# Second order of pair sums and turns behind the output tiles, with convolution low parts on GpSimd

**Profiler page.** How to read it: one execution, slowest core, us unless ns; L and a number is a source line. 1 busy time by engine, 2 the same in 40 slices (tenths; PEclk the granted TensorE clock), 3 DMA queues, 4 the chain that set the end, 5 groups by cost and what they waited for, 6 DMA issues and landing times.

```text
span 1303.7 us, 16907 instructions
## 1 busy us (share of the span) xinstructions
PE 1256.6 (96%) x6169; PEld 1056.4 (81%) x6169; DVE 733.3 (56%) x1324; ACT 504.2 (39%) x902; POOL 823.9 (63%) x638
## 2 busy tenths in 40 slices
PE   8989999999998899999699999999999999999997
PEld 7967788888877898887588888888888888888886
DVE  3687999999979888359734334444433430004104
ACT  3376222321348788202433333333333324324422
POOL 2240667896978331027798777777777767668963
PEclk9999999999999999999899999999999999999999
DMA  5240122220011120432022232232123266444343
GB/s 195 70 97 21 49 50 57 72 58 22 12 41 42 29 86 24 147 113 105 33 98 65 97 98 81 82 97 82 49 97 97 81 242 242 145 146 146 145 153 122
DMA packets 82330, 120.16 MB, mean 92 GB/s; under 512 B 4788, under 2 KB 56264, under 8 KB 82248
## 3 DMA queue, kind: packets, MB, share of 16 engines
q1 hardware_dynamic: 82248, 119.08, 28.1%
HBM read 91.79 MB, written 19.92 MB: 86 GB/s over the span
## 4 chain that ended last, share of the span: by engine, by line
PE 88%; DVE 6%; issue 2%; ACT 2%; POOL 2%; DMA 1%; SPq 0%; DVEq 0%; ACTq 0%; POOLq 0%
PE banks L622 26%; PE banks L624 26%; PE banks L623 26%; PE banks L836 2%; PE banks L889 2%; DVE scores L1820 1%; PE banks L787 1%; PE banks L857 1%; PE banks L858 1%; PE banks L804 1%; PE banks L805 1%; DVE pt L1924 1%; DVE logit_s L2027 1%; PE banks L638 0%; DMA xs<-in_x 0%
## 5 line engine op out<-in xcount | busy, mean ns | idle before, releaser
L1836 DVE TENSOR_SCALAR_CACHE_REDUCE mask<-scores,small 128x384 bf16<-128x384 f32 (+1 forms) x186 | 163.7, 944 | 1.1
L1632 POOL TENSOR_TENSOR ring_lo<-sum,ring_hi 128x512 fp32r<-128x512 f32 x88 | 114.2, 1300 | 48.0 <-ACT ring_hi L1332 48.0
L622 PE MATMUL banks<-act_hi,ring_hi 128*128 128x512 f32 x352 | 137.8, 392 | 0.4 <-DVE act_lo L2079 0.4
L624 PE MATMUL banks<-act_hi,ring_lo 128*128 128x512 f32 x352 | 137.5, 390 | 0.0
L623 PE MATMUL banks<-act_lo,ring_hi 128*128 128x512 f32 x352 | 137.4, 390 | 0.0
L622 PE MATMUL banks<-wd_hi,h_hi 128*128 128x512 f32 x352 | 137.0, 389 | 0.0
L623 PE MATMUL banks<-wd_lo,h_hi 128*128 128x512 f32 x352 | 136.9, 389 | 0.0
L624 PE MATMUL banks<-wd_hi,h_lo 128*128 128x512 f32 x352 | 136.9, 389 | 0.0
L1704 POOL TENSOR_TENSOR wd_lo<-wd_raw,wd_hi 128x2048 fp32r<-128x2048 f32 x22 | 101.4, 4609 | 38.8 <-ACT wd_hi L1396 38.7
L1332 ACT ACTIVATE ring_hi<-sum 128x512 fp32r<-128x512 f32 x88 | 55.0, 630 | 167.6 <-PE banks L624 67.2
L1451 POOL TENSOR_TENSOR w_lo<-w_raw,w_hi 128x384 fp32r<-128x384 f32 (+3 forms) x72 | 78.3, 1113 | 60.6 <-ACT w_hi L1085 59.8
(11 more groups left out here) (266 smaller groups left out, 3151.8 us busy)
## 6 DMA issues: line engine op xcount, KB each, us to landing
gu_raw<-in_w_gate_up SPq DMA_DIRECT2D x22, 1024.0 KB, 5.1
wd_raw<-in_w_down SPq DMA_DIRECT2D x22, 1024.0 KB, 7.5
h_store<-hid SPq DMA_DIRECT2D x11, 1024.0 KB, 5.1
h_raw<-h_store SPq DMA_DIRECT2D x44, 256.0 KB, 3.5
w_raw<-in_w_in SPq DMA_DIRECT2D x32, 192.0 KB, 2.7
w_raw<-in_w_in SPq DMA_DIRECT2D x24, 256.0 KB, 2.8
xs<-in_x SPq DMA_DIRECT2D x8, 512.0 KB, 5.7
wo_raw<-in_w_out SPq DMA_DIRECT2D x16, 256.0 KB, 6.4
```

The lines of the kernel that those rows point to most:

```text
L622: pe.matmul(dst, a[0], b[0], start=first, stop=False)
L624: return pe.matmul(dst, a[1], b[0], start=False, stop=last)
L1632: pool.tensor_tensor(ring_lo[:, slot], src, ring_hi[:, slot].bitcast(F32), ALU.subtract).then_inc(ring_low, 1)
L1836: c = dve.tensor_scalar(mask[:, part(b)], scores[:, part(b)], threshold(j), 0.0, ALU.is_ge, ALU.add, accum_out=count[:, j:j + 1])
```

**Timings so far.**

| | before |
|---|---|
| median of 3 runs | 1307.32 us (1305.66 to 1318.4) |
| profiled execution, its own time | 1305.45 us |
| its span in the profile | 1303.7 us |
| TensorE busy, share of the span | 1256.6 us, 96% |
| VectorE busy | 733.3 us, 56% |
| ScalarE busy | 504.2 us, 39% |
| GpSimd busy | 823.9 us, 63% |
| granted TensorE clock, mean | 0.994 |
| TensorE in the chain that ended last | 88% |

**Reference program.**

```python
def reference(x, w_in, conv_w, mix_norm_g, w_out, ln1_g, ln1_b, w_gate_up, w_down, ln2_g, ln2_b):
    ...
        attn_out = _dsa_attention(q, k, v, qi, ki, wi)
        conv_out = _short_conv(h, gate_b, gate_c, conv_w[layer])
        g = mix_norm_g[layer]
        mixed = jnp.concatenate([_rms_norm(attn_out, g[:ATT_WIDTH]),
                                 _rms_norm(conv_out, g[ATT_WIDTH:])], axis=-1)
        x = _layer_norm(DEEPNORM_ALPHA * x + mixed @ w_out[layer], ln1_g[layer], ln1_b[layer])
        gate, up = jnp.split(x @ w_gate_up[layer], 2, axis=-1)
        ffn = (jax.nn.silu(gate) * up) @ w_down[layer]
        x = _layer_norm(DEEPNORM_ALPHA * x + ffn, ln2_g[layer], ln2_b[layer])
    return x
```

**Modification.** The row blocks of the second half of the output tiles are taken in the order 0, 1, 4, 2, 3, 5, 6, 7. The twenty-eight turns have a list with banks of their own: twelve are done behind output tiles, one behind the last, then the four early products, then fifteen turns. Pairs 0 and 1 are summed on GpSimd, pairs 2 and 3 on VectorE. Normalising is split another way: VectorE subtracts the mean and applies the gain in one instruction, ScalarE scales by the root, GpSimd adds the bias (VectorE for the last block). The stores of x1 begin between loads of the residual. In attention all convolution low parts are done by GpSimd in four instructions (before, two by GpSimd and four half ones by VectorE), and the logits of small units 30 and 31 go to banks 2 and 3.

```diff
@@ -335,7 +335,6 @@
                 tiles += [(g, None, b) for b in range(NB)]
         IDX_TILES = NB + NSEL
         IDX_BANKS = {0: (None, 4), 1: (None, 5), 2: (0, 1)}
-        POOL_CONV = (2, 3)
         CONV_ORDER = (2, 3, 0, 1)
...
@@ -366,7 +365,10 @@
 
         def dots_of(u):
 
-            return wide[:, u % 2 * 512:u % 2 * 512 + 512] if u < LARGE0 else DOT[u % 2]
+            if u < LARGE0:
+                bank = u % 2 + 2 * (u >= LARGE0 - 2)
+                return wide[:, bank * 512:bank * 512 + 512]
+            return DOT[u % 2]
 
...
@@ -414,9 +415,9 @@
 
         def bank_of_product(u, n):
 
-            if n == 0:
-                return 2 + u % 2
-            return 7 if (u, n) == (1, 4) else PRODUCT_BANK[n]
+            if u < 2 and n in (0, 4):
+                return {(0, 0): 5, (1, 0): 0, (0, 4): 1, (1, 4): 6}[u, n]
+            return 2 + u % 2 if n == 0 else PRODUCT_BANK[n]
 
...
+        ROWS2 = (0, 1, 4, 2, 3, 5, 6, 7)
+        PLACE = {b: q for q, b in enumerate(ROWS2)}
+        TURNS = [("row", b, half) for b in range(NB // 2) for half in range(2)]
+        TURNS += [("pair", p, kind) for p in range(NB // 2) for kind in range(5)]
+        TURN_BANK = (4, 5, 6, 7, 2, 3, 4, 5, 6, 7, 2, 3, 4) + (7, 2, 3, 4) * 4
+        NTURN = len(TURNS)
+
+        def tile_of(m):
+
+            return (0, m) if m < NB else (1, ROWS2[m - NB])
+
         def turned_home(n):
...
+            what, p, kind = TURNS[n]
             seq, late = slice(p * P, (p + 1) * P), slice((p + 4) * P, (p + 5) * P)
...
+        def third_home(p):
+
+            return (y[:, 4, 0:512], y[:, 5, 0:512], pair_sum[:, 4, :], y[:, 0, 512:DM])[p]
+
         def turn_bank(n):
 
-            return ps[:, 4 + n % 2, :] if n < NB else ps[:, PAIR_BANKS[(n - NB) % 4], :]
-
-        NTURN = NB + 5 * (NB // 2)
+            return ps[:, TURN_BANK[n], :]
 
...
             for m in range(11, 2 * NB):
                 load_res(m)
-            for b in range(NB):
-                store_x1(b)
+                if m >= 13:
+                    store_x1(ROWS2[m - 13])
+            for q in range(3, NB):
+                store_x1(ROWS2[q])
...
-                if i == LARGE0:
-                    pe.wait_ge(logits_ready, LARGE0)
-                elif i >= 2:
+                if i >= 2:
                     pe.wait_ge(logits_ready, i - 1)
-                if i == LARGE0 + 1:
+                if i == LARGE0 - 2:
                     pe.wait_ge(heads_summed, SMALL - 1)
...
             def mix(m):
-                half, b = divmod(m, NB)
...
                     pe.wait_ge(logits_ready, NU)
-                    pe.wait_ge(conv_lo, 2 * CT - 2 * len(POOL_CONV))
-                    pe.wait_ge(conv_lo2, len(POOL_CONV))
+                    pe.wait_ge(conv_lo, CT)
...
-            def turn_pair(p):
-
-                sources = (y[:, p + 4, 512:DM], pair_sum[:, 4, :] if p == 3 else y[:, p + 4, 0:512],
-                           y[:, p, 0:512], y[:, p, 512:DM], pair_sum[:, p, :])
-                pe.wait_ge(normed, p + 5)
-                for kind, src in enumerate(sources):
-                    n = NB + 5 * p + kind
-                    if kind:
-                        pe.wait_ge(*((last_summed, kind) if p == 3 else (pairs_summed, 4 * p + kind)))
-                    if n >= NB + 4:
-                        pe.wait_ge(x1_lo, n - 3)
-                    elif n >= NB + 2:
-                        pe.wait_ge(res_added, 2 * NB)
-                    else:
-                        pe.wait_ge(x1_lo, n - 1)
-                    for j in range(4):
-                        t = pe.transpose(turn_bank(n)[:, j * P:(j + 1) * P], src[:, j * P:(j + 1) * P], ident[:])
-                    t.then_inc(x1_turned, 1)
+            def turn_x1(n):
+
+                what, p, kind = TURNS[n]
+                if what == "row":
+                    src = y[:, p, 512 * kind:512 * kind + 512]
+                    pe.wait_ge(normed, PLACE[p] + 1)
+                else:
+                    src = (y[:, p + 4, 512:DM], third_home(p), y[:, p, 0:512], pair_sum[:, p, :], y[:, p, 512:DM])[kind]
+                    pe.wait_ge(normed, PLACE[p + 4] + 1)
+                    if kind and p >= 2:
+                        pe.wait_ge(last_summed, 4 * (p - 2) + kind)
+                    elif kind:
+                        pe.wait_ge(pairs_summed, 4 * p + kind)
+                if n < 6:
+                    pe.wait_ge(turned_lo, len(order))
+                else:
+                    pe.wait_ge(x1_lo, n - 5 if n < 13 else n - 3)
+                for j in range(4):
+                    t = pe.transpose(turn_bank(n)[:, j * P:(j + 1) * P], src[:, j * P:(j + 1) * P], ident[:])
+                t.then_inc(x1_turned, 1)
+
+            ROW_TURNS = {2: (0, 1), 3: (2, 3), 5: (4, 5), 6: (6, 7, 8, 9, 10, 11)}
+            for q in range(NB):
+                mix(NB + q)
+                for n in ROW_TURNS.get(q, ()):
+                    turn_x1(n)
...
-                elif n and u >= 1 and (u, n) != (1, 4):
+                elif n in REST and u == 1 or n and u >= 2:
                     pe.wait_ge(combined, nth_sum(u - 1, {1: "u2", 2: "v", 3: "u3", 4: "c11", 5: "c21", 6: "c12"}[n]))
-                elif (u, n) == (0, 6):
-                    pe.wait_ge(combined, nth_sum(1, "c11"))
+                elif u < 2:
+                    if (u, n) == (0, 0):
+                        pe.wait_ge(x1_lo, NB)
+                    elif n in (0, 4):
+                        pe.wait_ge(res_added, 2 * NB - (n == 0))
+                        pe.wait_ge(x1_lo, NB + (u == 1 and n == 4))
+                    elif n == 1:
+                        pe.wait_ge(first_copied, 2)
+                    elif n == 2:
+                        pe.wait_ge(combined, nth_sum(0, "c11"))
                 for k in range(4):
                     mm = three(ps[:, bank_of_product(u, n), :], (ring_hi[:, slot, k, :], ring_lo[:, slot, k, :]),
                                (hi[:, k, :], lo[:, k, :]), k == 0, k == 3)
                 mm.then_inc(product_done, 1)
 
-            pe.wait_ge(x1_lo, NB)
+            turn_x1(12)
             product(0, 0)
             product(1, 0)
-            turn_pair(0)
             product(0, 4)
-            turn_pair(1)
             product(1, 4)
-            turn_pair(2)
-            turn_pair(3)
+            for n in range(13, NTURN):
+                turn_x1(n)
             pe.wait_ge(x1_lo, NTURN)
             for u in range(UNITS):
                 for n in range(7) if u >= 2 else REST:
...
                 act.activation(turned_home(n)[0], turn_bank(n).rearrange("p (k s) -> p k s", k=4), ACT.Copy
                                ).then_inc(x1_hi, 1)
+
+            def scale_row(q):
+                b = ROWS2[q]
+                act.wait_ge(gained1, q + 1)
+                act.wait_ge(root_ready, q + 1)
+                act.activation(y[:, b, :], y[:, b, :], ACT.Copy, scale=rstd[:, q % 2:q % 2 + 1]).then_inc(scaled1, 1)
 
             def ring_high_of(u, n):
...
             act.wait_ge(mixed, NB)
             act.activation(spare, eps_col, ACT.Silu)
-            for b in range(NB // 2):
-                x1_high(2 * b)
-                x1_high(2 * b + 1)
-                if b in (1, 2):
+            HIGHS = {2: (0, 1), 3: (2, 3), 5: (4, 5), 6: (6, 7), 7: (8, 9, 10, 11)}
+            for q in range(NB):
+                for n in HIGHS.get(q, ()):
+                    x1_high(n)
+                if q == NB - 1:
+                    copy_first(0)
+                scale_row(q)
+                if q in (1, 2):
                     for u in range(2):
-                        ring_high_of(u, 4 * (b - 1))
-            copy_first(0)
-            for n in range(NB, NB + 5):
+                        ring_high_of(u, 4 * (q - 1))
+            copy_first(1)
+            for n in range(12, 23):
                 x1_high(n)
-            copy_first(1)
-            for n in range(NB + 5, NTURN):
+            ring_high_of(0, 1)
+            ring_high_of(0, 2)
+            for n in range(23, NTURN):
                 x1_high(n)
-            for n in REST:
+            for n in REST[2:]:
                 ring_high_of(0, n)
             silu_of(0, "c11")
             for n in REST[:3]:
...
                     for b in (6, 7):
                         rotate(q_raw, Q_TILE0, q_rotated, b, turn_u3, turn_v3)
-                if i == 27:
-                    for c in POOL_CONV:
+                if i in (27, 28):
+                    for c in (CONV_ORDER[:3], CONV_ORDER[3:])[i - 27]:
                         pool.wait_ge(conv_hi, 2 * CONV_ORDER.index(c) + 2)
                         pool.tensor_tensor(act_lo[:, CT + c, :], conv[:, c, :], act_hi[:, CT + c, :].bitcast(F32),
-                                           ALU.subtract).then_inc(conv_lo2, 1)
+                                           ALU.subtract).then_inc(conv_lo, 1)
             root_heads(NB - 1)
 
...
@@ -1647,33 +1666,50 @@
```

(209 more changed lines are left out.)

20 lines of the change are left out of this document (7 added, 13 removed).

**After the run.** Run time went down by 1.0%.

| | before | after |
|---|---|---|
| median | 1309.11 us (1304.95 to 1318.4, 20 runs) | 1296.05 us (1293.52 to 1306.37, 20 runs) |
| profiled execution, its own time | 1305.45 us | 1295.9 us |
| its span | 1303.7 us | 1294.0 us |
| granted TensorE clock, mean | 0.994 | 0.995 |
| TensorE busy | 1256.6 us | 1256.2 us |

The ratio is 0.990, 95% interval 0.9877 to 0.9924: the kernel is faster by 1%.

A forecast was written before the change was run, and what follows sets the result against it. Around the change the kernel was taken as bound by handovers to TensorE, not its sum of work. Gains of 7 us before the fifth product and 2 and 1 in attention, 10 off 1307, gave 1297 us, range 1290 to 1304.

The forecast's parts named there:

- The main cause: Last output tile to fifth gate-up product: TensorE idles on one long series, its four longest waits 11.1 us together.
- The gain of 7 us: Last output tile to fifth gate-up product: 11.1 us of waits less 4 that stay, about 7 us gained.
- VectorE's tail: Behind the last output tile: eight pair sums on VectorE, 13 us, with the bias about 15.
- 1.64 us a sum: Price of each of VectorE's eight pair sums behind the last output tile, 13 us for all.
- The 4 us of remaining wait: Behind the last tile: VectorE needs about 15 us, TensorE has 11 us of products and a few turns; about 4 stays.
- The low parts: Fifteen behind VectorE's sums and bias, 0.62 us each, with TensorE turning along with them.
- The wait for the low part of the gate-up weights: Before the fifth product: no term of its own; the ring's low parts were said to get done meanwhile.
- The attention terms: Attention stretch: four low parts leaving VectorE counted as 2 us, the other banks as 1 us.
- The banks: Attention: take away the 1.5 us wait at the first large unit, move a summed-heads wait two units forward; 1 us gained.
- The way to the other side: Ahead of the fifteen turns: GpSimd falls behind, the last row comes 12 us later; then 1309 us, not faster.

**Why the prediction came out right, and where its steps did not.**

The prediction was 1297 us, 10 us less than the 1307.32 us of the kernel before (a median of three), in a range of 1290 to 1304. The measured median is 1296.05 us, against 1309.11 for twenty executions of the kernel before, and the spans of the two profiled executions, from which every term here is read, differ by 9.7 us.

**The main cause** was named: TensorE waited for a serial series of normalising, pair sums, turns and low parts between the last output tile and the fifth gate-up product, and the change takes most of that series off its path. The waits there fell from 12.2 to 4.8 us, and the time from the first output tile to the fifth product from 128.9 to 119.1 us. (The rest of these 9.8 us is work: TensorE was busy for 116.6 us of that stretch before and for 114.4 after, in part since less of it fell at half clock.) Each half of the reordering gives a part: with the four early products ahead of the turns alone it is 124.7 us, with the new order of sums and turns but the products between them 123.6 us. The gain of 7 us that was put on this stretch was too small by 2.8 us at the fifth product, and by 1.2 once the clock behind it is counted.

**VectorE's tail was mis-sized in two ways.** The prediction let eight pair sums and a bias, 15 us in all, follow the last output tile. Its price of 1.64 us a sum comes from rows in which GpSimd was summing at the same time. In the changed kernel GpSimd is done at 618.5 us, and the sums beside an idle GpSimd took 0.69 us; from the first sum at 617.3 us to the first low part behind them at 624.9 the tail is 7.7 us. That it is GpSimd's sums which stretch VectorE's was tried in the kernel before: with GpSimd's cut to 8 columns, VectorE's sum of 1.64 us took 0.73. The step that failed here is the use of a duration from a contended stretch for a stretch in which the contender has gone. And the tail did not begin where it was put: the last output tile ended at 611.0 us, and VectorE came to its first sum 6.3 us later, behind three low parts and the last block's residual, statistics and gain, which the prediction's sum leaves out. So the first low part came 13.9 us behind the last tile, where 15 were forecast. That these agree is luck.

**The 4 us of remaining wait** were therefore about right in size (4.8 measured): 2.2 us before the fourth of the fifteen turns behind the products, for VectorE's first low part, and 1.7 us before the fifth product, for its last, with 0.9 in smaller ones. The low parts, priced at 0.62 us each or 9.3 us for fifteen, took 10.6 us for that many (from the start of the first of sixteen at 624.92 to that of the last at 635.51 us), with short gaps in which VectorE waited for ScalarE's high parts.

**The wait for the low part of the gate-up weights**, 2.6 us, was passed over with the words that these low parts get done meanwhile. They do, but only since ScalarE's high parts of two of these weights stand ahead of its last five turns in the changed order. With GpSimd's twelve pair sums cut to almost nothing in the kernel before, the old order kept this wait, and the stretch from the first product to the fifth shrank by 4.9 us alone, not by the 11.3 us of the change.

**The attention terms** were 2 us for four low parts off VectorE and 1 us for other banks. The output tiles begin 1.9 us earlier. The banks gave nothing: they took away a wait of 1.4 us at the first large unit and brought one of 1.3 us for the summed heads at unit 30, which the prediction had named as a price and taken for smaller. The 1.9 us are those of two other waits for VectorE, which fell from 1.8 to 0.4 and from 1.2 to 0.7 us; no run has the banks or the low parts alone. Put into the kernel before by itself, the attention part moved the output tiles 2.1 us ahead and the end 0.6 us back (ratio 1.0009, 0.9974 to 1.0044), with TensorE at half clock for 17.0 us and not 10.3, part of it on the fifth product. With the attention part taken out of the changed kernel, the output tiles began 1.9 us and the end came 2.1 us later, so there it seems to keep its 2 us, though the intervals of the two ratios overlap.

**The clock was left out.** At half clock TensorE was busy for 5.75 us before and for 6.8 after. The piece of before lay mostly where other engines set the pace: with extra matmuls that kept the clock up there, the stretch from the first product to the fifth fell from 36.5 to 35.1 us, and the clock then fell on the fifth product and took 1.5 us back (ratio 0.9987, 0.9949 to 1.0026). So up to 1.4 of the 9.8 us may be the clock, and the time from the first output tile to the fifth product is 8.4 us shorter than even in that kernel. One piece of after lies on the fifth product and costs 1.6 us. So the sum is 1.9 + 9.8 - 1.6 - 0.4 = 9.7 us (0.4 us behind the start of the down projection has no explanation here). It is close to the predicted 7 + 3 because the stretch was put too small by 2.8 us, the attention part too large by 1.1, and 2.0 us went where no term stood: that the total fits is luck as well.

**The way to the other side**, a last row 12 us later because GpSimd falls behind, did not come. Its last root ends at 619.4 us (618.45 and 0.99), against 614.9 before (613.84 and 1.05), 4.5 us later, but the last row with its bias is done at 622.2 us, against 622.0 before (619.79 and 2.17). The four products that TensorE does from 611.0 to 622.0 us cover that.

**What to carry to other kernels.**

Where the fastest engine waits at the end of a long series across several engines, first look for work of its own that needs none of the series and put that ahead, then take members of the series to before the point where they all pile up; here the two gave 4.2 and 5.3 us in the stretch and added up. Price a moved operation from a stretch that looks like its new place: the same sum was 1.64 us beside a busy GpSimd and 0.69 us beside an idle one. Count too what the engine still has to do ahead of the moved work: here 6.3 us. And follow an in-order engine's whole list: one step placed behind the last turn kept a 2.6 us wait alive even when the sums ahead of it were gone.

**What the runs showed of the hardware.**

VectorE's 128 x 512 sum from and to SBUF took 1.64 us where GpSimd ran its own sums and 0.69 us where it did not, while its low parts, which read one operand from PSUM, stayed at 0.68 us beside the same GpSimd sums, as in this row of the kernel before:

```profile
628.56 0.68 DVE L2079 TENSOR_TENSOR act_lo<-banks,act_hi 128x512 fp32r<-128x512 f32 x1
```

The Trainium skill, page "SBUF — State Buffer", section "SBUF: two separate sides", says that the port pair of VectorE and GpSimd is "an exclusive lock, not a bandwidth split", taken for a whole instruction, and that a VectorE operation with two SBUF inputs is one that needs it, against a GpSimd operation that reads SBUF. By that rule the low parts are free and the sums wait their turn; the trace agrees, 0.68 against 1.64 us.

Pieces at half clock came behind TensorE's waits in every kernel tried, and their place moved with the edits: before, one lay at 622.6 to 632.9 us; with extra matmuls in the waits at 645.9 to 649.3. The stretch from the fifth product to the down projection was 408.1 and 408.2 us where no half clock touched it, 409.6 to 409.8 us with one piece of 3.4 us, and 411.1 us in the changed kernel without its attention part, with one from 636.6 to 643.5 us. Only the levels 0.50 and 1.00 stood in any of these pieces. The Trainium skill, page "TensorE: Matmul & The Clock Gate", section "What's actually happening", gives these two, 1.2 and 2.4 GHz; the trace agrees.

The clock can fall in attention too, behind short waits. In the profiled execution of the kernel before with the products ahead, whose attention code is that of the kernel before:

```profile
395.00:413.80 18.80, 17.35 (x131) 15.39 (x129) 16.39 (x42) 16.71 (x46) 16.85 (x21) 1.00 0.18 41
413.80:417.00 3.20, 1.60 (x11) 1.29 (x11) 3.17 (x8) 1.59 (x4) 3.12 (x3) 1.00 0.40 91
417.00:451.20 34.20, 33.64 (x144) 31.49 (x143) 20.74 (x48) 16.02 (x38) 7.04 (x7) 0.50 0.07 17
```

In the 3.2 us ahead of the fall TensorE was busy for 1.60, with two waits for VectorE of 1.4 and 0.5 us. Then for 34.2 us the clock was half although TensorE was busy for 33.64 of them, and the output tiles began at 531.4 us and not 519.0. That is 12.4 us in one execution, more than the change. In the profiled execution of the kernel before, TensorE was busy for 1.30 us of the same 3.2, and the clock stayed at 1.00:

```profile
413.80:417.00 3.20, 1.30 (x9) 1.10 (x10) 3.19 (x7) 1.30 (x4) 3.12 (x2) 1.00 0.41 93
```

What decides it was not tried.
